# A smaller first token group, and an earlier cast of the last weight block, in the projection of a hybrid decoder step

### Which function is being tuned?

```python
def rmsnorm(x, g):
    x32 = x.astype(jnp.float32)
    r = lax.rsqrt(jnp.mean(x32 * x32, axis=-1, keepdims=True) + RMS_EPS)
    return (x32 * r * g.astype(jnp.float32)).astype(x.dtype)

def project(h, w_in, b_igate, b_fgate):
    B, T, _ = h.shape
    p = jnp.einsum('btd,dc->btc', h, w_in).astype(jnp.float32)
    splits = np.cumsum(PROJ_SIZES)[:-1].tolist()
    qa, ka, va, oa, ia, fa, qb, kb, vb, qc, kc, vc = jnp.split(p, splits, axis=-1)
...
def sandwich_layer(x, mixer, w_in, b_igate, b_fgate, b_sb, g_mlstm, w_out,
                   g_pre_mix, g_post_mix, g_pre_mlp, g_post_mlp, w_up, w_down):
    h = rmsnorm(x, g_pre_mix)
    qa, ka, va, oa, ia, fa, qb, kb, vb, qc, kc, vc = project(h, w_in, b_igate, b_fgate)
    h_a, y_b, y_c, state = mixer(qa, ka, va, ig, lf, qb, kb, vb, qc, kc, vc, b_sb)
    x = x + rmsnorm(merge(h_a, oa, y_b, y_c, g_mlstm, w_out, x.dtype), g_post_mix)
    u = jax.nn.relu(jnp.einsum('btd,df->btf', rmsnorm(x, g_pre_mlp), w_up))
    x = x + rmsnorm(jnp.einsum('btf,fd->btd', jnp.square(u), w_down), g_post_mlp)
```

### What was edited?

The first group still is 256 tokens as loaded in all, but its first 128 tokens come slice by slice and its other 128 in one transfer behind them, cast and squared in two pieces. `first_rows` does one token tile in place of two. The weights of the last stage, `kA`, are cast at the last unit of `oA`, ahead of that unit's eviction on ScalarE, in place of at the first unit of `qA`.

```diff
-        def weights_at(s):
-
-            if s + 1 < len(STAGES):
-                return start_of[s] + (4 if end_of[s] - start_of[s] >= 4 else 0)
+        def weights_due(u):
+
+            return [s + 1 for s in range(1, len(STAGES) - 1)
+                    if u == (end_of[s - 1] if s == len(STAGES) - 2 else start_of[s] + (4 if end_of[s] - start_of[s] >= 4 else 0))]
...
         def pieces(g):
 
-            return [(k, k + 1) for k in range(KD)] if g == 0 else [(k, k + 4) for k in range(0, KD, 4)]
+            if g == 0:
+                return [(k, k + 1, 0, P) for k in range(KD)] + [(k, k + 4, P, XG) for k in range(0, KD, 4)]
+            return [(k, k + 4, 0, XG) for k in range(0, KD, 4)]
...
-                sp.dma_start(tokens(XR, k, 0, XG), A["x_turned"][0, :, k, :]).then_inc(first_in[k], 16)
+                sp.dma_start(tokens(XR, k, 0, P), A["x_turned"][0, :, k, 0:P]).then_inc(first_in[k], 16)
+            sp.dma_start(tokens(XR, slice(0, KD), P, XG), A["x_turned"][0][:, :, P:XG]).then_inc(x_in[0], 16)
...
-                    pool.wait_ge(sq_ok, pieces_by(g, k))
+                    pool.wait_ge(sq_ok, pieces_by(g, k, XG - 1))
...
-                high(0, k, k + 1)
-                squares(0, k, k + 1)
+                high(0, k, k + 1, 0, P)
+                squares(0, k, k + 1, 0, P)
                 if k == KD // 2:
                     load(1)
             act.dma_start(XRo[:, :, OWN:MINE], A["xs_turned"]).then_inc(s_in, 16)
             load(2)
+            act.wait_ge(x_in[0], 16)
+            for piece in pieces(0)[KD:]:
+                high(0, *piece)
+                squares(0, *piece)
             act.wait_ge(consts, 1)
             group(1)
...
                 for u in range(start_of[s], end_of[s] + 1):
-                    if u == weights_at(s):
-                        weights(s + 1)
+                    for ahead in weights_due(u):
+                        weights(ahead)
                     if units[u][1] != "keys":
                         leave(u)
...
             for k in range(KD):
                 weights(0, k)
-                low(0, k, k + 1)
+                low(0, k, k + 1, 0, P)
+            for piece in pieces(0)[KD:]:
+                low(0, *piece)
             group(1)
...
-                    for t in range(TG):
-                        ins = rows_product(0, t, k, PP[t][:, 0:columns(STAGES[0])])
-                        if k == KD - 1:
-                            ins.then_inc(mm_ok, 1)
+                    ins = rows_product(0, 0, k, PP[0][:, 0:columns(STAGES[0])])
+                ins.then_inc(mm_ok, 1)
...
-                    for t in range(TG, SMP + 1):
+                    for t in range(1, SMP + 1):
                         token_rows(t)
```

More of the change, by code:

```diff
@@ L266, in pieces, with pieces_by @@
         def pieces(g):
-            return [(k, k + 1) for k in range(KD)] if g == 0 else [(k, k + 4) for k in range(0, KD, 4)]
-        def pieces_by(g, k):
+            if g == 0:
+                return [(k, k + 1, 0, P) for k in range(KD)] + [(k, k + 4, P, XG) for k in range(0, KD, 4)]
+            return [(k, k + 4, 0, XG) for k in range(0, KD, 4)]
+        def pieces_by(g, k, t):
             before = sum(len(pieces(i)) for i in range(g))
-            return before + sum(a <= k for a, _ in pieces(g))
+            return before + max((i + 1 for i, (a, _, ta, te) in enumerate(pieces(g) if g < GROUPS_X else [(0, KD, 0, XG)]) if a <= k and ta <= t < te), default=0)
         def whole_stores(u):
@@ L515, in load, with high, squares @@
                 act.dma_start(tokens(XR, slice(0, KD), g * XG, (g + 1) * XG), A["x_turned"][g]).then_inc(x_in[g], 16)
-            def high(g, a, e):
-                act.activation(tokens(XH, slice(a, e), g * XG, (g + 1) * XG), tokens(XR, slice(a, e), g * XG, (g + 1) * XG), ACT.Copy).then_inc(xh_ok, 1)
-            def squares(g, a, e):
+            def high(g, a, e, ta, te):
+                act.activation(tokens(XH, slice(a, e), g * XG + ta, g * XG + te), tokens(XR, slice(a, e), g * XG + ta, g * XG + te), ACT.Copy).then_inc(xh_ok, 1)
+            def squares(g, a, e, ta, te):
                 j = g * KD + a
@@ L525, in squares @@
                     act.wait_ge(sum_ok, done_g * (KD - 1) + max(done_k, 1))
-                act.activation(SQ[:, j % NSQ:j % NSQ + e - a, :], tokens(XR, slice(a, e), g * XG, (g + 1) * XG), ACT.Square).then_inc(sq_ok, 1)
+                act.activation(SQ[:, j % NSQ:j % NSQ + e - a, ta:te], tokens(XR, slice(a, e), g * XG + ta, g * XG + te), ACT.Square).then_inc(sq_ok, 1)
             def group(g):
@@ L532, in group @@
                         load(g + 2)
-                    for a, e in pieces(g):
-                        high(g, a, e)
-                        squares(g, a, e)
+                    for piece in pieces(g):
+                        high(g, *piece)
+                        squares(g, *piece)
                 elif g == GROUPS_X:
@@ L629, in weights, with low @@
                                          in1=part(WH, s, k, 0, n).bitcast(F32), op0=ALU.mult, op1=ALU.subtract).then_inc(wl_ok, 1)
[L631 to L634, removed]
+            def low(g, a, e, ta, te):
+                cols = (slice(a, e), g * XG + ta, g * XG + te)
+                dve.wait_ge(xh_ok, pieces_by(g, a, ta))
+                dve.wait_ge(sq_ok, pieces_by(g, a, ta))
                 dve.tensor_tensor(tokens(XL, *cols), tokens(XR, *cols), tokens(XH, *cols).bitcast(F32), ALU.subtract).then_inc(xl_ok, 1)
@@ L638, in group @@
                 if g < GROUPS_X:
-                    for a, e in pieces(g):
-                        low(g, a, e)
+                    for piece in pieces(g):
+                        low(g, *piece)
                 elif g == GROUPS_X:
-                    dve.wait_ge(xh_ok, pieces_by(GROUPS_X, 0))
+                    dve.wait_ge(xh_ok, pieces_by(GROUPS_X, 0, 0))
                     dve.wait_ge(ssq_ok, 1)
@@ L759, in _ @@
                 for u in range(start_of[s], end_of[s] + 1):
-                    if u == weights_at(s):
+                    for ahead in weights_due(u):
                         for k in range(KD):
-                            weights(s + 1, k)
+                            weights(ahead, k)
                     if units[u][1] == "keys":
@@ L846, in token_rows @@
                     if s == 0:
-                        pe.wait_ge(xl_ok, pieces_by(t // TG, k) if t < SMP else pieces_by(GROUPS_X, 0))
+                        pe.wait_ge(xl_ok, pieces_by(t // TG, k, t % TG * P) if t < SMP else pieces_by(GROUPS_X, 0, 0))
                     ins = rows_product(s, t, k, out)
```

### What did one profiled run look like?

How to read it: one execution, slowest core, us unless ns; L and a number is a source line. 1 busy time by engine, 2 the same in 40 slices (tenths; PEclk the granted TensorE clock), 3 DMA queues, 4 the chain that set the end, 5 groups by cost and what they waited for, 6 DMA issues and landing times. The chain is left out here.

```text
span 976.4 us, 15504 instructions; the slowest of 8 cores (962.5 to 976.4 us)
## 1 busy us (share of the span) xinstructions
PE 873.4 (89%) x6277; PEld 811.1 (83%) x6277; DVE 425.5 (44%) x720; ACT 372.5 (38%) x626; POOL 200.7 (21%) x249
## 2 busy tenths in 40 slices
PE   5999999999999997997559998967779699999994
PEld 4999889998799997996539997854469499999994
DVE  4533133202541013123268884665655556663322
ACT  5653221310222123123248763444554455543320
POOL 3873000000000000000246660020305122210113
PEclk9899999999999999998569999977789799999997
DMA  7622323534155236345799804637408044554421
GB/s 195 205 94 97 121 87 126 185 90 131 65 160 172 81 122 190 92 153 157 175 259 236 196 1 93 229 118 288 159 22 287 40 173 173 187 191 185 173 87 45
DMA packets 83071, 142.50 MB, mean 146 GB/s; under 512 B 30582, under 2 KB 68568, under 8 KB 74296
## 3 DMA queue, kind: packets, MB, share of 16 engines
q1 hardware_dynamic: 72920, 117.88, 39.7%
q0 software_dynamic: 1616, 16.25, 4.9%
q10 hardware_dynamic: 8464, 7.38, 2.6%
HBM read 112.25 MB, written 35.50 MB: 151 GB/s over the span
## 5 line engine op out<-in xcount | busy, mean ns | idle before, releaser
L856 PE MATMUL pj_PP<-pj_WH,pj_XHf 128*128 128x384 f32 (+2 forms) x448 | 143.3, 320 | 13.7 <-DVE pj_XLf L635 13.5
L857 PE MATMUL pj_PP<-pj_WL,pj_XHf 128*128 128x384 f32 (+2 forms) x448 | 140.7, 314 | 0.0
L858 PE MATMUL pj_PP<-pj_WH,pj_XLf 128*128 128x384 f32 (+2 forms) x448 | 140.6, 314 | 0.0
L2557 DVE TENSOR_TENSOR ml_WL<-ml_WR,ml_WH 128x2048 fp32r<-128x2048 f32 x35 | 80.8, 2310 | 52.4 <-ACT ml_WH L2501 52.4
L856 PEld LDWEIGHTS pj_PP<-pj_WH,pj_XHf 128*128 128x128 f32 x448 | 86.7, 194 | 15.8 <-issue 5.6
L2607 PE MATMUL ml_PP<-ml_IH,ml_WH 128*128 128x264 f32 x320 | 93.0, 291 | 5.7 <-DVE ml_IL L2566 3.0
L2608 PE MATMUL ml_PP<-ml_IL,ml_WH 128*128 128x264 f32 x320 | 92.0, 287 | 0.0
L2609 PE MATMUL ml_PP<-ml_IH,ml_WL 128*128 128x264 f32 x320 | 91.9, 287 | 0.0
L628 DVE SCALAR_TENSOR_TENSOR pj_WL<-pj_WR,pj_g_pre,pj_WH 128x384 fp32r<-128x384 f32 (+2 forms) x72 | 37.4, 585 | 114.7 <-ACT pj_WH L512 107.2
L857 PEld LDWEIGHTS pj_PP<-pj_WL,pj_XHf 128*128 128x128 f32 x448 | 86.9, 194 | 0.0
L858 PEld LDWEIGHTS pj_PP<-pj_WH,pj_XLf 128*128 128x128 f32 x448 | 86.5, 193 | 0.0
(11 more groups left out here) (431 smaller groups left out, 1993.3 us busy)
## 6 DMA issues: line engine op xcount, KB each, us to landing
ml_WR<-in_w_up SPq DMA_DIRECT2D x16, 1024.0 KB, 5.0
ml_WR<-in_w_down SPq DMA_DIRECT2D x16, 1024.0 KB, 4.9
pj_XRf<-in_x_turned ACTq DMA_DIRECT2D x6, 1024.0 KB, 7.8
pb_K<-scratch_kX SPq DMA_DIRECT2D x12, 512.0 KB, 10.3
scratch_kX<-pj_KH SPq DMA_DIRECT2D x18, 256.0 KB, 2.4
scratch_kX<-pj_KL SPq DMA_DIRECT2D x18, 256.0 KB, 2.7
pc_K<-scratch_kX SPq DMA_DIRECT2D x8, 512.0 KB, 19.4
ml_WR<-in_w_out SPq DMA_DIRECT2D x4, 1024.0 KB, 8.7
```

Of the source, the lines that this page charges most:

```text
L856: pe.matmul(out, tokens(XH, *x), hi, start=(k == 0), stop=False)
L857: pe.matmul(out, tokens(XH, *x), lo, start=False, stop=False)
L858: return pe.matmul(out, tokens(XL, *x), hi, start=False, stop=(k == KD - 1))
L2557: dve.tensor_tensor(WL[b % RW][:, :], WR[b % RW][:, :], WH[b % RW][:, :].bitcast(F32), ALU.subtract).then_inc(wl_ok, 1)
```

### How fast was the old version?

| | before |
|---|---|
| time, median of 3 runs | 985.54 us (982.77 to 996.95) |
| profiled execution, time | 978.45 us |
| profiled execution, span of the slowest core (6) | 976.4 us (cores: 962.5 to 976.4) |
| mean granted TensorE clock of core 6 | 0.935 |
| TensorE busy, share of the span | 873.4 us, 89% |
| ScalarE busy | 372.5 us, 38% |
| VectorE busy | 425.5 us, 44% |
| GpSimd busy | 200.7 us, 21% |

### What did the forecast say?

TensorE was taken to set the end at both places in the projection. 3 us at the start plus 5.5 at the end made 8.5 of 985.5 us, and a little more for the median: 976 us, range 967 to 984.

### Did it help?

New time over old: 0.9918, so faster.

| | before | after |
|---|---|---|
| time, median of 12 runs each | 984.31 us | 976.19 us |
| ratio, after to before | | 0.9918 (95% interval 0.9895 to 0.9941) |
| span of the slowest core in the profile | 976.4 us (core 6) | 972.6 us (core 7) |
| mean span of the 8 cores in the profile | 970.3 us | 964.0 us |
| DMA packets, bytes | 83071, 142.50 MB | 84111, 142.50 MB |

The ratio is a gain of 8.1 us, with 5.8 to 10.3 inside the interval; it leaves disturbed runs out. Measured once more, beside another set of runs of the kernel before, the changed kernel came out at 0.9939 (0.9921 to 0.9957), a gain of 6 us. So 6 to 8 us is what there is to explain.

The account below looks back on a forecast made before the run.

Parts of the forecast that it names:

- The end: End of the projection: earlier last weight cast spares TensorE's 6.70 us wait; of some 8 us gained, 5.5 come through.
- the discount: Projection's end: late eviction stays at 456.29, stores queue behind it, last evictions need buffers; 8 us becomes 5.5.
- The start: Projection's start: second token group perhaps 2 us earlier, plus part of the stretch at clock 0.50; 3 us taken.
- The sum: Whole kernel: 3 us at the projection's start plus 5.5 us at its end, 8.5 of 985.5 us.
- The other side: Projection: slower small transfers delay the second group, stores alone set the end, GpSimd's late sums cost: 988 us; no separate chance.
- The opening: Projection: TensorE sets the end at both places and waits only for these stalls and a few short ones.

Follow-up runs that it names:

- the second profile: The changed kernel unaltered, measured and profiled again on another chip, against the kernel before: 0.9939 (0.9921 to 0.9957), 977.38 us.
- the four kernels measured on the first chip of the experiments: Kernel before with earlier cast only, with smaller token group only; changed kernel with stores reordered, with 18 extra matmuls: 0.9964, 1.0004, 0.9919, 0.9916.

### Why the prediction came out right, and where a step of it missed

The main cause of the gain is the place of the cast of the last weight block. Before, ScalarE took an eviction first that waited 8.55 us for a store, and cast the last block behind it at 456.66; TensorE stood for 6.70 us. With the cast put ahead of that eviction, and nothing else changed, TensorE no longer waits for these weights on any core, the stretch from the cast of the `oA` weights (the third stage from the end) to the next phase's first load takes 29.3 us in place of 34.9 (means over 8 cores), and the kernel takes 0.9933 and 0.9964 of its time before in two measurements. The whole change took 0.9939 and 0.9918 in its two.

- **The end, forecast at 5.5 us: it held.** The forecast was that TensorE gains some 8 us, and that 5.5 come through, since the waiting eviction stays where it is and the last stores hang behind it. The stretch shrank by 5.6 us with the cast alone and by 5.2 to 5.8 in the changed kernel. The reason for the discount was right in kind: in the changed kernel the last evictions waited for the stores of the queries (2.4 to 2.8 us on six of the cores), and with those stores put ahead of the late eviction's store that wait was gone or under 1 us. But the two sizes behind the 5.5 were both too large, and their errors cancel. TensorE gained less than 8 us: from the `oA` cast to its last matmul it took 31.1 us before and 24.8 after, 6.4 us less (7.5 in the second profile, 7.1 with the cast alone). And the tail held back 1.1 to 1.7 us of that, not 2.5; of this the order of the stores is a part only, as with the stores swapped the stretch from the cast of the `qA` weights to the next phase was 18.3 us in place of 18.7 and 19.0.
- **The start, forecast at 3 us: this step failed.** It was to come from the second group of tokens arriving perhaps 2 us earlier and from part of the stretch at a granted clock of 0.50. The second group's load was issued earlier (10.5 in place of 12.0 us on the mean of the cores), but it took 9.4 us to land in place of 8.0, and the group's cast began at 20.57 us in place of 20.83: 0.3 us, not 2. The hole in the transfers (0.32 busy) was filled (1.04), but with the other half of the first group, which used to come earlier; what had to move ahead of the second group's landing was 4.1 MB, before 3.9. And the stretch at 0.50 of the clock stayed, for the gap only moved from behind the first group's second tile to ahead of it, and is still some 3 us. What is left is a gap 1.3 us shorter (3.13 in place of 4.45 on the mean of the cores), and TensorE some 1 us further on when the second group's first tile is through. By itself the smaller group left the kernel at 1.0004 (0.9982 to 1.0025). Filling the gap with matmuls whose output is overwritten kept the clock at 1.00 and brought TensorE 1.5 us further on; that much lay in a clock that the change did not touch. The Trainium skill, "TensorE: Matmul & The Clock Gate", section "What's actually happening", has it that the throttled state is the default and that activity releases it; the traces agree, with 0.50 behind the idle gap and 1.00 where the matmuls filled it.
- **The sum, 8.5 us: right within the interval, by terms that do not both hold.** Of two comparisons of the whole change with the kernel before, the first gave 8.1 us, the second 6.0; the traces account for 5.6 us at the end and 1 at the start. A median of 976 us was forecast and 976.19 measured, but that closeness is luck: 2 us of the forecast lay in a term that was not there, and the first comparison was the higher of the two.
- **The other side, that smaller transfers bring the second group later and that GpSimd's late sums cost time: it did not come.** The second group landed at 19.9 us in place of 20.1, and though GpSimd starts its sums at 18.70 us in place of 9.04, TensorE waits for them nowhere in the projection.
- **The opening, that TensorE waits for little else in the projection: a little too narrow.** Before the change it also stood 2.51 us for a low part within the first group, and later 3.5 us once for an eviction by ScalarE. Neither is a term of the sum.

### What carries over to other kernels?

An engine that runs its list in order passes one entry's wait on to all behind it: here ScalarE's wait of 8.55 us for a store became 6.70 us of TensorE's. Where an eviction waits for a store and a cast that another engine needs stands behind it, look whether the cast's own inputs have long been there, and put it ahead. When work is moved to close a gap, look where the gap goes and what the clock does behind it: a gap that only moves ahead of another tile gives back its difference in length, here 1.3 us, not its length of 4.45. And when a hole in the transfers is filled, ask whether fewer bytes then come ahead of the one that is waited for: here there were as many, and a load issued 1.5 us earlier landed 0.2 us earlier.

### What was not expected of the hardware?

On core 7 in the run with swapped stores the granted clock was 0.81 over the windows from 446 to 456 us, while TensorE was busy for the whole of each (2.00 of 2.00 us); core 6 had 0.81 from 446 to 454 us, and cores 0 to 4 had 1.00. So a core can be granted neither the full clock nor the 0.50 that follows a gap while it has work all the time. In the changed kernel shown above core 7 had 1.00 in the same windows. Stretches at 0.81 stand in the profiles of the four kernels measured on the first chip of the experiments, most of all on cores 6 and 7 (118 to 136 us in sum on each), and in none of the other four, those of the kernel before and the changed kernel among them. The kernel with the cast alone has them on the first chip and none on the second, so they do not come with the change.

A store of 128 KB behind an eviction had landed only 8.55 us after ScalarE came to wait for it (8.3 to 9.1 us over the 8 cores). The DMA view of the kernel before from 447 to 457 us (queue, packets, MB, share of 16 engines) shows what ran:

```profile
q0 software_dynamic: 208, 1.31, 53.0%
q1 hardware_dynamic: 720, 0.66, 25.1%
```

The first queue carries the loads of keys that GpSimd issued at 442 us for a later phase; they take twice the share of the queue with the stores. On every core, while its ScalarE waits, the first queue has 0.47 to 0.59 of the 16 engines and the second 0.27 to 0.35. The Trainium skill, "DMA: Bandwidth & Descriptors", section "Issuing engines are not separate DMA queues", has it that transfers started by ScalarE, SyncE or GpSimd run on the same 16 DMA engines and interleave; the trace agrees so far that both queues have their share of the 16 in one window. That these loads cause the long wait was not tried.
